# A later load of the second tile of x, with its squares and sums behind the first normed tile

## What was changed

Two places of the plan change. The transfers of the second tile of x waited for the landing of block 0 (`ring_in[0]`), and now wait for that of block 3 (`ring_in[3]`). The unit `("stats", 1)`, the squares, sums and root of that tile, stood between the third and the fourth modulation block, and now stands behind the eight `app0` units of the first tile, at the end of the head.

```diff
         self.units.append(("stats", 0))
         for j, bi in enumerate(ada0):
-            if j == 3:
-                self.units.append(("stats", 1))
             self.ada(0, j, bi)
         for c in range(NCH):
             self.units.append(("app0", 0, c))
+        self.units.append(("stats", 1))
...
-            for n, after in enumerate(([], [(ring_in[0], 0)], [(ring_in[2], 6)], [(ring_in[2], 6)])):
+            for n, after in enumerate(([], [(ring_in[3], 3)], [(ring_in[2], 6)], [(ring_in[2], 6)])):
                 for s, v in due(*after):
                     e.wait_ge(s, v)
                 for c in range(NCH):
```

## What the kernel has to compute

```python
cond = jax.nn.silu(c)
for layer in range(DEPTH):                               # DEPTH = 4, D_MODEL = 1024, SEQ = 2048
    mod = cond @ ada_w[layer] + ada_b[layer]             # (B,6D)
    sh1, sc1, g1, sh2, sc2, g2 = jnp.split(mod, 6, axis=-1)
    h = modulate(rms_norm(x, norm_mix_g[layer]), sh1, sc1)
    y = short_conv_mixer(h, sc_w_in[j], sc_conv_w[j], sc_w_out[j])    # mlstm_mixer in odd layers
    x = x + (1 + g1)[:, None, :] * y
    h = modulate(rms_norm(x, norm_ffn_g[layer]), sh2, sc2)
    x = x + (1 + g2)[:, None, :] * conv_ffn(h, ...)
# short_conv_mixer: gb, gc, u = split(h @ w_in, 3);  y = (gb * causal_dwconv(gc * u)) @ w_out
```

## The kernel as it stood

| | |
|---|---|
| median of 3 runs | 2938.33 us (2933.33 to 3141.74) |
| profiled execution, its own time | 2935.09 us |
| its span on the slowest core (core 4) | 2933.5 us |
| spans of the 8 cores | 2920.2 to 2933.5 us |
| TensorE matmul busy | 2832.7 us (97%) |
| VectorE busy | 2012.1 us (69%) |
| ScalarE busy | 1282.2 us (44%) |
| GpSimd busy | 953.1 us (32%) |
| idle TensorE, first slice of 40 (73 us) | about 0.8 of the slice |

### One profiled run, no edit

One profiled execution on the slowest core, in us unless ns is written; L12 is line 12 of the kernel. 1 busy time (PEld: TensorE's weight loads), 2 busy tenths in 40 slices (PEclk: granted clock), 3 DMA queues, 4 the chain that ended last, 5 costly groups with the idle time before them and its releaser, 6 DMA issues.

```text
span 2933.5 us, 42949 instructions; the slowest of 8 cores (2920.2 to 2933.5 us)
## 1 busy us (share of the span) xinstructions
PE 2832.7 (97%) x14544; PEld 1316.0 (45%) x14544; DVE 2012.1 (69%) x2742; ACT 1282.2 (44%) x2229; POOL 953.1 (32%) x858
## 2 busy tenths in 40 slices
PE   2999999999999999999999999999999999999998
PEld 1444444444454444444444444444445454444443
DVE  1667678778674667877786667787786565766764
ACT  3233452564444335347422335427626352542661
POOL 1110352253162525325310014415515261440540
PEclk9999999999999999999999999999999999999999
DMA  9977568667757546775784546685684846557443
GB/s 173 156 101 106 81 92 129 94 87 120 109 82 110 92 72 88 119 103 86 111 121 64 87 72 94 90 130 82 96 127 76 114 65 94 80 76 107 76 65 115
DMA packets 330854, 289.40 MB, mean 99 GB/s; under 512 B 60816, under 2 KB 310928, under 8 KB 330640
## 3 DMA queue, kind: packets, MB, share of 16 engines
q0 software_dynamic: 270800, 255.97, 60.7%
q1 hardware_dynamic: 59840, 30.69, 4.7%
HBM read 521.61 MB, written 8.39 MB: 181 GB/s over the span
## 4 chain that ended last, share of the span: by engine, by line
PE 89%; DMA 6%; DVE 2%; issue 1%; ACT 1%; POOL 0%; DVEq 0%; another core or an unknown queue 0%; ACTq 0%; POOLq 0%; SPq 0%
PE ps L825 41%; PE ps L834 16%; PE ps L802 10%; PE ps L813 6%; PE ps L912 3%; PE ps L925 3%; PE ps L884 2%; DMA work<-work 2%; PE ps L856 2%; DMA ring<-ada_w 2%; DMA ring<-ffn_w_down 2%; DVE work L1039 1%; PE ps L969 1%; PE ps L791 0%; PE ps L846 0%
## 5 line engine op out<-in xcount | busy, mean ns | idle before, releaser
L825 PE MATMUL ps<-h_sb,ring 128*128 128x512 bf16 x5632 | 1218.8, 379 | 0.0
L825 PEld LDWEIGHTS ps<-h_sb,ring 128*128 128x128 bf16 x5632 | 550.1, 98 | 661.7
L1142 DVE SCALAR_TENSOR_TENSOR work<-ps,params_sb,work 128x1023 bf16<-128x1023 f32 x352 | 451.6, 1283 | 306.3 <-ACT halo_u L1357 155.0
L834 PE MATMUL ps<-work,ring 128*128 128x512 bf16 x2464 | 536.2, 379 | 8.6 <-DMA ring<-ffn_w_down 6.4
L1009 DVE SCALAR_TENSOR_TENSOR x_sb<-ps,mods,x_sb 128x512 f32<-128x512 f32 x480 | 355.6, 749 | 246.5 <-PE ps L813 106.1
L1487 POOL TENSOR_TENSOR work<-work 128x1024 bf16<-128x1024 bf16 x176 | 374.2, 2126 | 322.8 <-ACT work L1369 318.1
L1146 DVE SCALAR_TENSOR_TENSOR work<-ps,params_sb,work 128x1022 bf16<-128x1022 f32 x352 | 451.1, 1282 | 37.9 <-DVE work L1142 1.4
L1356 ACT ACTIVATE work<-ps,params_sb 128x1024 bf16<-128x1024 f32 x176 | 212.0, 1204 | 391.8 <-PE ps L825 391.8
L834 PEld LDWEIGHTS ps<-work,ring 128*128 128x128 bf16 x2464 | 240.7, 98 | 300.6 <-issue 11.4
L802 PE MATMUL ps<-h_sb,ring 128*128 128x512 bf16 x1472 | 320.6, 379 | 0.0
L1270 ACT ACTIVATE h_sb<-work,mods 128x512 bf16<-128x512 f32 x192 | 138.1, 722 | 404.5 <-DVE work L997 404.4
(11 more groups left out here) (137 smaller groups left out, 2188.3 us busy)
## 6 DMA issues: line engine op xcount, KB each, us to landing
ring<-ffn_w_up POOLq DMA_DIRECT2D x80, 1024.0 KB, 10.0
ring<-ffn_w_down POOLq DMA_DIRECT2D x30, 1024.0 KB, 11.2
ring<-ada_w POOLq DMA_DIRECT2D x24, 1024.0 KB, 12.5
ring<-ada_t POOLq DMA_DIRECT2D x24, 1024.0 KB, 10.2
ring<-ml_w_in POOLq DMA_DIRECT2D x24, 1024.0 KB, 11.1
ring<-sc_w_in POOLq DMA_DIRECT2D x32, 512.0 KB, 9.6
ring<-ffn_w_down POOLq DMA_DIRECT2D x16, 768.0 KB, 8.3
x_sb<-xT SPq DMA_DIRECT2D x32, 256.0 KB, 11.5
```

The lines of the kernel that those rows point to most:

```text
L825: i = e.matmul(ps[:, b + t2, :], lhsT=slot(bi)[:, k, m * 128:(m + 1) * 128], rhs=h_sb[:, hf, k, tile(t2)], start=k == 0, stop=k == 7)
L834: i = e.matmul(ps[:, b, :], lhsT=slot(bi)[:, k, (mc % 4) * 128:(mc % 4 + 1) * 128], rhs=actv[:, kb * 8 + k, tile(t2)], start=k == 0, stop= ...
L1142: e.scalar_tensor_tensor(out=acc[:, 1:1024], in0=psf[:, o:o + 1023], scalar=col(fcw + NUP + q), in1=acc[:, 1:1024], op0=ALU.mult, op1=ALU. ...
```

## Measured

New time over old: 1.0034, so close to no change.

The changed kernel took 2949.89 us (median of its ten executions), and the ratio to the kernel before is 1.0034 with a 95% interval of 1.0019 to 1.0049: 0.34% slower, 10.0 us of 2938.33 us. Some executions of both kernels were in a slower state (the cores of one die at a lower granted clock) and are left out of the ratio, but not of that median. The profiled execution took 2948.88 us; its span on the slowest core, core 6, is 2947.3 us.

A forecast was written before the change was run, and what follows sets the result against it. The prediction took the first 75 us to be bound by transfers, TensorE waiting for modulation blocks. First-projection copies moving from 67.4 to 77.4 us gave +10 us, kept to the end: 2938 + 10 = 2948 us, range 2939 to 2957.

The forecast's parts named there:

- The fourth modulation block comes 7.5 us earlier: First 75 us: without the second tile's contention, the fourth block is used at 49.8 us, 7.5 us earlier.
- A block was taken at 7.2 us: Modulation blocks, first 75 us: three blocks at 7.2 us each take about 21.6 us instead of 29.1.
- The second tile, released 21 us later, takes as long as before: Second tile of x: starts at 49.8 instead of 28.3; last square again begins 20.4 us later, near 70.2.
- The 16 matmuls of the first projection wait for the sums and then take 5.6 us: First projection on TensorE: starts near 71.7 instead of 60.94 behind eight sums; matmuls take 0.35 us each, 5.6 in all.
- The sum: copies 10 us later, kept to the end: ScalarE's copies of the first tile's projection start near 77.4 instead of 67.39; the +10 us loss stays.
- The way to no loss: Second tile lands within 10 us instead of 20; the 7.5 us gain and later sums cancel, time stays 2938 us.
- The forecast drawn from the sum: Whole kernel: 2948 us, range 2939 to 2957; chances faster by over 2% 0.01, within 2% 0.97, slower 0.02.

## Review

### Why the prediction was right in its sum, and where it was not

The main cause of the measured 10 us is the second tile of x, which lands about 20 us later than before and now ends last: with its load moved behind the fourth modulation block it shares the DMA engines with the weight blocks that are fetched ahead, and TensorE has its sums in front of the first projection. When those blocks were held back until the tile had landed, with everything else as in the changed kernel, the ratio to the kernel before fell from 1.0034 to 1.0006 (0.9995 to 1.0017), and the copies of the second tile's projection from 82.5 to 72.6 us, against 72.8 before. From the use of the fourth modulation block to these copies it took 17.8 us before, 35.3 us in the changed kernel and 25.7 us with the blocks held back. So the 9.7 us by which the copies moved are an earlier modulation (-7.8 us), the order that puts the squares and sums of the second tile behind the first (+7.9 us) and the tile that lands beside the weight blocks (+9.6 us).

- *The fourth modulation block comes 7.5 us earlier.* Right: 7.8 us, 55.05 to 47.23 (means of the cores). The three blocks behind the first took 19.4 us instead of 27.3. It is a real gain, and it buys nothing: the later squares and sums alone take it back. A block was taken at 7.2 us and measured 6.5; the gain came out all the same, since the stretch before was shorter too on the mean of the cores (27.3 us, not 29.1).
- *The second tile, released 21 us later, takes as long as before.* Right. From the use of the block that releases it to its last square's end it took 48.72 - 27.76 = 21.0 us before and 68.41 - 47.23 = 21.2 us after. That this time is shared bandwidth was only assumed in the prediction; holding the weight blocks back bore it out, with 6.8 us instead of 12.4 from issue to landing of a piece. The Trainium skill, page "DMA: Bandwidth & Descriptors", section "Queues, rings and completion order", says that each DMA engine takes turns, packet by packet, between the queues that have work for it. By that rule a tile on SyncE's queue must slow down beside GpSimd's blocks, and the trace agrees: 12.4 us for a piece with 1.20 MB of weights moved beside the tile in 14 us, 6.8 us with 0.35 MB.
- *The 16 matmuls of the first projection wait for the sums and then take 5.6 us.* Right in both. They start 10.3 us later (68.94 against 58.65), and the copies follow 5.6 us after that (74.52). When the sums were put behind those matmuls, 3.8 us between the last square and the second tile's copies went away, and the kernel was 6.2 us over before instead of 10.0.
- *The sum: copies 10 us later, kept to the end.* Right: 9.7 us at the first tile's copies, 9.7 at the second's, and 10.0 us in the times. The rest of the kernel took 2848.9 us against 2847.4. That the time met the forecast to the microsecond is luck: its interval reaches from 5.6 to 14.4 us.
- *The way to no loss: the tile lands within 10 us, and the earlier modulation and the later sums cancel.* The tile did not land so early here, it took about 21 us. The rest of it held: with the weight blocks held back it landed in 12.1 us, the two cancelled (8.1 us against 7.9), and the loss was gone.
- *The forecast drawn from the sum: within 2% with chance 0.97, and a range that begins at 2939 us, at no loss.* This is the step that failed. It files the loss under "no change". Its only reason to leave no loss open was a tile that lands within 10 us because fewer blocks compete with it; no row was given for that, and the runs showed 21.2 us from release to last square, as before. Every term of the sum lay on the path with no slack behind it, so the forecast to draw was a small but certain slowdown. Measured was one of 10.0 us, 0.34%, and its interval, 0.19 to 0.49%, leaves out zero.

What the prediction gave no price of their own are the two halves of the change, and each costs alone: with only the load moved the kernel took 12.3 us more than before, with only the squares and sums moved 6.5 us more, though then all of x was there. In the latter, ScalarE got to the eight squares only behind the first tile's h, and TensorE sat idle for 9.3 us in front of the sums.

### What to carry to other kernels

A load moved out of the way of an urgent one is not free: ask what will share the engines with it at its new time, and which wait ends last once it is late. Where weights fetched ahead are not needed for a while (here the held block was issued at 60 us and used at 81), it can be they that should wait, and not the input. Here that took back the whole loss, but made nothing faster than the kernel before. On an engine that works in order, a unit whose input comes late belongs behind everything whose input is already there; here that was worth 3.8 us.

### What was not expected of the hardware

- With only one weight block beside it the tile needed 12.1 us where 14.4 were expected from the sum of the block's time and the tile's cost to the blocks (6.5 + 7.9 us). Only 0.35 MB of weights moved beside the tile, about a third of a block, so that the whole block's time was too much to add.
- The first matmuls behind a pause were slower than the later ones, and by how much differed with what stood before them. The 16 matmuls of the first projection took 6.14 us behind eight sums that had come one by one (changed kernel), and 3.61 us behind sums that had run as a block of 3.50 us (blocks held back), though the granted clock is shown as 1.00 for 60 to 73 us in both (core 6). On the mean of the cores it was 5.6 us against 4.0 from the start of these matmuls to their copies. What sets this pace is not shown.
- Where the sums followed the first projection instead, the granted clock did show the lower level, 1.2 GHz: it was 0.50 from 60 to 72 us, with TensorE busy for 3.93 of 12 us. Its windows, slowest core (busy us and instructions of each engine, then the granted clock, the DMA share and GB/s):

```profile
47.00:60.00 13.00, 7.68 (x50) 2.66 (x50) 6.01 (x12) 7.86 (x13) 0.87 (x1) 0.97 1.16 192
60.00:72.00 12.00, 3.93 (x7) 0.62 (x6) 0.00 (x0) 4.33 (x8) 0.00 (x0) 0.50 1.07 183
72.00:82.00 10.00, 7.65 (x24) 2.44 (x25) 5.66 (x8) 7.03 (x11) 0.00 (x0) 0.61 0.86 134
```

The second tile's copies weren't held up by it, since its matmuls were paced by h; on the slowest core the copies came 0.62 us behind the last h, as in the changed kernel.
